# Adding the relative bias in the row maximum's pass on VectorE, from a tile in query order, in place of a matmul that flips it

## The chip, the cores and the metric

One core of a Trainium2 chip runs the kernel. The metric is device time in microseconds of one execution. Engines are called as in the profile: PE is the matrix engine (PEld its weight loads), DVE is VectorE, ACT is ScalarE, POOL is GpSimd, SP the sync engine that issues most DMAs.

## What is computed

One inference step of a one-layer decoder trunk: a norm with per-sequence shift, scale and gate, one projection to q, k, v and u, an attention head group and a state-space (S5) group beside each other, an output projection, and a mixture of experts. The change touches the attention of the prompt alone (512 tokens, 8 heads of 64). Its reference, cut to what matters:

```python
for w, r in zip(WINDOWS, DILATIONS):            # (128, 1), (512, 4), (2048, 16)
    bias = bias_tab[t5_bucket(jnp.clip(j, 0, steps) * r)]
    s = jnp.einsum('bnqrhd,bnkrhd->bnrhqk', qr, kb) + bias[None, None, None]
    s = jnp.where(mask[None, :, None, None], s, -jnp.inf)
    m = jnp.max(s, axis=-1)
    p = jnp.exp(s - m[..., None])
    ...
return merge_branches(ms, dens, nums)
```

The three branches share keys, so the kernel forms one dense causal row for each query: score plus g(query - key), where g holds, for a head and a distance, the learned bias and the logarithm of how many branches contain that distance (or -1e30 where none does). A row's softmax over that sum is the merged result.

## The kernel before, in words

All data is f32. An instruction stream is written out by hand for each engine; streams meet through counting semaphores. In order of time: the modulation matmuls (L1543), the z projection (L1623, L1606), the decode bias (L1635), the decode S5 input (L1643), the **attention stage** (L1651 to L1687), then the S5 recurrence with the decode attention woven in, the output projection (L1849), the routing and the experts (L1944, L1963).

The bias values. PE and VectorE make `gsb` (8 heads x 640 distances, line 223). ACT stores it to DRAM as `g_d` (L713, semaphore `gst`). For each head, SP loads a tile `toep[:, h % 2, :]` of 128 x 512 (L433 to L440) whose row p begins at element 640 h + p of `g_d`: row p is g shifted by p, and this runs against the order of the queries in a block. Two such tiles exist; the load for head h >= 2 waits until the scores of head h - 2 are done (`S`). At h = 2 SP also issues two tiles of the decode key cache.

The attention stage is 32 steps `st`, one for each head and each block of 128 queries (`qt` = 0 to 3); a step's row holds m = 128 (qt + 1) keys. Its parts, two steps apart in each stream:

- **scores** (PE, L1651): q times k for 64 rows into PSUM bank `st % 2` (L1657), and on top a second matmul (L1659) of the constant `flip` (the identity with its rows reversed) with the bias tile, which puts the bias rows into query order and adds them. In the profile each of the two shows as a pair (x2), as an f32 matmul does.
- **row_max** (VectorE, L1118): reduces the PSUM bank to the row maximum (L1122), negates it (L1123), and signals `sm`.
- **exponential** (ACT, L744 to L752): exp of the PSUM bank with the negated maximum, into `Sb[:, st % 2, :]`, with the row's sum; signals `P`.
- **probs_t** (PE, L1662): transposes `Sb` in blocks of 128 into another bank (in the profile L1532); signals `pt`. ACT copies it to `PTs` (L756).
- **pv** (PE, L1671): the transposed blocks with v, 64 columns each (L1675). **head_out** (VectorE, L1125) divides by the row's sum (L1129, L1132).

PE's order is scores(st), probs_t(st - 1), pv(st - 2); VectorE's is row_max(st), head_out(st - 2); ACT's is the exponential of st, then the copy for st. Scores(st) wait for `P` of two steps back, because the bank is read by that exponential.

Behind the stage ACT squares the attention rows (L760); GpSimd then issues, among others, a zero fill of `y_d` (L598) and the store of `out_ssm_s` (L601). VectorE's decode softmax (L1226 to L1237) waits for that store, as it reuses the states' space; it adds a bias and takes the maximum in one instruction, `tensor_tensor_reduce` (L1232, L1234).

Of the kernel before, what the change touches and what calls it, by code (L numbers as in the profile page):

```python
# [12 lines left out]
F32 = mybir.dt.float32  # L13
U32 = mybir.dt.uint32
I32 = mybir.dt.int32
ALU = mybir.AluOpType
ACT = mybir.ActivationFunctionType
AX = mybir.AxisListType

P = 128  # L20
D = 1024
KD = D // P
SEQ = 512
# [6 lines left out]
QT = SEQ // P  # L30
ORDER3 = (0, 1, 2, QT, 3)
HEADS, DH = 8, 64
# [120 lines left out]
def build(nc, I, O):  # L153
    ctx = ExitStack()
    with ctx:
        _build(nc, I, O, ctx)

def _build(nc, I, O, ctx):
    B0 = 16512  # L160

    def at(name, shape, off, dt=F32):
        assert off % 32 == 0 and B0 + off + 4 * int(np.prod(shape[1:])) <= 229368, name
        return nc.alloc_sbuf_tensor_at(name, shape, dt, offset=B0 + off)

    def sem(name):
        return ctx.enter_context(nc.semaphore(name))
# [22 lines left out]
    def cst(name, rows=P):  # L190
        a, b = CCOL[name]
        return const[0:rows, a:b]
# [3 lines left out]
    def small(name, cols, rows=P, dt=F32):  # L196
        t = at(name, [rows, cols], sm_at[0], dt)
        sm_at[0] += (4 * cols + 31) // 32 * 32
        assert sm_at[0] <= HT, name
        return t  # L200
# [8 lines left out]
    stat = small("stat", 64)  # L209
# [14 lines left out]
    toep = at("toeplitz", [P, 2, SEQ], HT)  # L224
    qkT = at("qkT", [P, 8, NTOK], QK)
# [23 lines left out]
    Sb = at("Sb", [P, 2, SEQ], W + 10240)  # L249
# [63 lines left out]
    ps = nc.alloc_psum_tensor("ps", [P, 8, 512], F32)  # L313

    mod_d = nc.dram_tensor("mod_d", [N_ADA, P, P], F32).ap()
    g_d = nc.dram_tensor("g_d", [HEADS, 640], F32).ap()
    h2_d = nc.dram_tensor("h2_d", [NTOK, D], F32).ap()
    y_d = nc.dram_tensor("y_d", [NTILE * P, D], F32).ap()

# [3 lines left out]
    def s(name):  # L324

        if name not in made:
            made[name] = sem("s_" + name)
        return made[name]
# [4 lines left out]
    s_toep = [sem(f"toep_full{i}") for i in range(2)]  # L333
# [43 lines left out]
    def _(sp):  # L377
# [13 lines left out]
        def item(i):  # L391

            if i >= R1:
                used(sp, i - R1)
            r = ring[i % R1]
            if i < IT_WIN:
                c = i - IT_ADA
                dst, src = r[:, :].rearrange("p (k n) -> p k n", k=KD), ada_v[:, :, 512 * c:512 * (c + 1)]
            elif i < IT_OH:
                c = i - IT_WIN  # L400
                dst, src = r[:, :].rearrange("p (k n) -> p k n", k=KD), win_v[:, :, 512 * c:512 * (c + 1)]
            elif i == IT_OH:
                dst, src = r[0:BUCKETS + 1, 0:TDEC * DK], I["oh_decode"]
            elif i < IT_WO:
                g, m = divmod(i - IT_KV, 8)
                n = 4 * g + m % 4
                dst, src = r[:, 0:4 * CK], I["cache_v" if m >= 4 else "cache_k"][n]
            else:
                c = i - IT_WO
                dst, src = r[:, :].rearrange("p (k n) -> p k n", k=KD), wo_v[:, :, 512 * c:512 * (c + 1)]  # L410
            sp.dma_start(dst, src).then_inc(rfull[i % R1], 16)
# [16 lines left out]
        for i in range(IT_OH, IT_KV + 2):  # L428
            item(i)

        sp.wait_ge(s("gst"), 16)
        sp.wait_ge(s("z"), 24)
        for h in range(HEADS):  # L433
            if h == 2:
                item(IT_KV + 2)
                item(IT_KV + 3)
            if h >= 2:
                sp.wait_ge(s("S"), QT * (h - 1))
            sp.dma_start(toep[:, h % 2, :], bass.AP(g_d.tensor, 640 * h, [[1, P], [1, SEQ]]))\
                .then_inc(s_toep[h % 2], 16)  # L440
        for i in range(IT_KV + 4, N_ITEMS):
            item(i)
# [30 lines left out]
        for u in range(2):  # L473
            for w, dst, src in expert(u, u):
                m = 3 * u + w
# [199 lines left out]
    def _(act):  # L675
        o = Order(act, s("act_order"))

        def f(out, in_, func, **kw):
            return nc.scalar.activation(out, in_, func, **kw)  # L679
# [26 lines left out]
        for n in range(8):  # L706
            act.wait_ge(s("btT"), n + 1)
            b, q = n // 4, n % 4
# [6 lines left out]
        for c in range(4, N_ADA):  # L715
            j = c - 4
            if j < NT:
# [3 lines left out]
                  accum_out=stat[0:w, j:j + 1]).then_inc(s("sq"), 1)  # L721
# [10 lines left out]
        for z in range(12):  # L732
            kind, c = divmod(z, 4)
            act.wait_ge(s("z"), 2 * z + 1)
            dst = qkT[:, 4 * kind + c, 0:HALF] if kind < 2 else uT[:, c, 0:HALF]
            f(dst, ps[:, z % 2, 0:HALF], ACT.Copy, scale=DH ** -0.5 if kind == 0 else 1.0).then_inc(s("za"), 1)
        act.wait_ge(s("za"), 12)
        act.wait_ge(s("zd"), 12)
        act.wait_ge(s("ve"), NT)
# [4 lines left out]
        for st in range(HEADS * QT):  # L744
            qt = st % QT
            m = P * (qt + 1)
            act.wait_ge(s("sm"), st + 1)
            if st >= 2:
                act.wait_ge(s("rd"), st - 1)
                act.wait_ge(s("pt"), st - 1)  # L750
            f(Sb[:, st % 2, 0:m], ps[:, st % 2, 0:m], ACT.Exp, bias=stat[:, 26 + st % 2:27 + st % 2],
              accum_out=stat[:, 28 + st % 2:29 + st % 2]).then_inc(s("P"), 1)  # L752
            act.wait_ge(s("pt"), st + 1)
            if st >= 2:
                act.wait_ge(s("pv"), st - 1)
            f(PTs[:, st % 2, 0:m], ps[:, 2 + st % 2, 0:m], ACT.Copy).then_inc(s("ptr"), 1)  # L756
# [81 lines left out]
        for p, j in enumerate(ORDER3):  # L838
# [5 lines left out]
            if p >= 2:  # L844
# [4 lines left out]
              accum_out=stat[0:w, j:j + 1]).then_inc(s("sq"), 1)  # L849
# [106 lines left out]
    def _(dve):  # L956
        o = Order(dve, s("dve_order"))
        v = nc.vector
# [77 lines left out]
        for j in range(NT):  # L1036
# [3 lines left out]
            if j >= 2:  # L1040
# [3 lines left out]
                op0=ALU.mult, op1=ALU.mult).then_inc(s("hA"), 1)  # L1044
# [73 lines left out]
        def row_max(st):  # L1118
            h, qt = divmod(st, QT)
            b, m = st % 2, P * (qt + 1)  # L1120
            dve.wait_ge(s("S"), st + 1)
            o(v.tensor_reduce(stat[:, 24 + b:25 + b], ps[:, b, 0:m], AX.X, ALU.max))  # L1122
            ts_(stat[:, 26 + b:27 + b], stat[:, 24 + b:25 + b], -1.0, None, ALU.mult).then_inc(s("sm"), 1)  # L1123

        def head_out(st):  # L1125
# [9 lines left out]
        for st in range(NST + 2):  # L1135
            if st < NST:
                row_max(st)
            if st >= 2:
                head_out(st - 2)
# [200 lines left out]
        for p, j in enumerate(ORDER3):  # L1340
# [3 lines left out]
            if p:  # L1344
# [3 lines left out]
                op0=ALU.mult, op1=ALU.mult).then_inc(s("hA"), 1)  # L1348
# [175 lines left out]
    def _(pe):  # L1524
        t_ = nc.tensor
        mm = t_.matmul
# [46 lines left out]
        for n in range(8):  # L1573
            b, q = n // 4, n % 4
# [20 lines left out]
        for it in range(N_WIN):  # L1595
# [3 lines left out]
            if it == 2:  # L1599
                for j in range(NT):  # L1600
# [3 lines left out]
                    for k in range(KD):  # L1604
                        if j < QT:
                            ins = mm(ps[:, 2 + j % 2, :], hT[:, k, tok(j)], r[:, 512 * k:512 * (k + 1)],  # L1606
                                     start=k == 0, stop=k == KD - 1)
# [8 lines left out]
            for c in range(4):  # L1616
# [3 lines left out]
                for n, out in enumerate((ps[:, zi % 2, 0:HALF], ps[:, 6 + zi % 2, 0:HALF])):  # L1620
                    cols = slice(HALF * n, HALF * (n + 1))
                    for k in range(KD):
                        ins = mm(out, r[:, 512 * k + P * c:512 * k + P * (c + 1)], hT[:, k, cols],  # L1623
                                 start=k == 0, stop=k == KD - 1)
# [8 lines left out]
        for b, (c0, c1) in enumerate(((0, 512), (512, DK))):  # L1633
            for t in range(TDEC):
                ins = mm(ps[:, 2 + b, 0:c1 - c0], padT[:, t, :], r[0:BUCKETS + 1, DK * t + c0:DK * t + c1],  # L1635
                         start=t == 0, stop=t == TDEC - 1)
# [4 lines left out]
        for n in range(2):  # L1641
            for t in range(STT):
                ins = mm(ps[:, 5 + n, NS * t:NS * (t + 1)], bt[n][:, t, :], uT[:, t // 4, SEQ:NTOK],  # L1643
                         start=True, stop=True)
# [6 lines left out]
        def scores(st):  # L1651
            h, qt = divmod(st, QT)
            rows = slice(64 * (h % 2), 64 * (h % 2) + 64)
            if st >= 2:
                pe.wait_ge(s("P"), st - 1)
            m = P * (qt + 1)
            mm(ps[:, st % 2, 0:m], qkT[rows, h // 2, P * qt:m], qkT[rows, 4 + h // 2, 0:m], start=True, stop=False)  # L1657
            pe.wait_ge(s_toep[h % 2], 16 * (h // 2 + 1))
            mm(ps[:, st % 2, 0:m], cst("flip"), toep[:, h % 2, SEQ - m:SEQ], start=False, stop=True)\  # L1659
                .then_inc(s("S"), 1)  # L1660

        def probs_t(st):  # L1662
# [16 lines left out]
        for st in range(NST + 2):  # L1679
            if st < NST:  # L1680
                scores(st)
            if 1 <= st <= NST:
                probs_t(st - 1)
            if st == 2:
                pe.wait_ge(s("buS"), 1)
            if st >= 2:
                pv(st - 2)  # L1687
# [108 lines left out]
        for q in range(4):  # L1796
            for n, r_ in ((n, r_) for n in range(2) for r_ in range(4)):
                t = 4 * q + r_
                ins = mm(ps[32 * r_:32 * r_ + 32, 7, NS * q:NS * (q + 1)], ct[n][:, t, :], hs[n][:, NS * t:NS * (t + 1)],
                         start=n == 0, stop=n == 1, tile_position=(0, 32 * r_))  # L1800
# [115 lines left out]
        for k in range(2):  # L1916
            for j in range(NT):
                ins = mm(ps[:, 2, 0:NTILE], slot1h[:, k, j, :], tt[:, k, j, :], start=k + j == 0,
                         stop=(k, j) == (1, NT - 1))
# [163 lines left out]
```

## Time and profile before

| what | value |
|---|---|
| timed runs | 1109.52, 1108.87 and 1143.79 us |
| their median | 1109.52 us |
| span of the profiled execution, first to last instruction | 1138.1 us |
| own time of the profiled execution | not listed apart; of the timed runs only 1143.79 is above its span, by 5.7 us |
| PE, DVE, ACT, POOL busy, share of the span | 80%, 33%, 14%, 18% |
| chain of work that ended last, by engine | PE 65%, DVE 14%, DMA 11%, issue 4%, SPq 4% |
| chain, by lines of the stage | L1659 3%, L1657 3%, L1675 2% |

How to read it: "busy" is the time in which an engine had an instruction running. The chain is followed back from the last instruction to whatever released each step, so a line's share in it is what it contributes to the end. The granted clock of PE is given as a share of 2.4 GHz; it was 1.00 or 0.50 in every stretch used here, and a mean in between is a stretch with both. A row of a group reads: line, engine, operation, output <- inputs, shapes, count | busy us, mean ns of one | idle time of the engine just before, and what ended it.

### The profile page before, as it was taken

How to read it: one execution, taken by the hardware profiler on the slowest of the kernel's cores; microseconds unless marked ns; L12 is line 12 of the kernel's file. 1: busy time of each engine (PE TensorE's matmuls, PEld its weight loads, DVE VectorE, ACT ScalarE, POOL GpSimd, SP SyncE). 2: the span in 40 equal slices, each digit the busy share in tenths (PEclk: the TensorE clock that was granted, in tenths of full speed). 3: DMA queues.
4: the chain of work that ended last, by engine and by line, in shares of the span. 5: the costliest groups of instructions: out<-in, count | busy, mean ns of one | idle time of the engine just before them, and what ended most of it. 6: DMA issues, size and time to landing. Idle time of an engine off the chain costs nothing.

```text
span 1138.1 us, 11619 instructions
## 1 busy us (share of the span) xinstructions
PE 914.7 (80%) x4582; PEld 544.7 (48%) x4582; DVE 378.3 (33%) x790; ACT 162.5 (14%) x346; POOL 205.6 (18%) x311
## 2 busy tenths in 40 slices
PE   2525999999999665756769839999999999998920
PEld 2425884875666553543325434444444444444410
DVE  3021233112223989997126350111111111110118
ACT  1212000002224011011302100111111101111023
POOL 1234000014000466675100000000000000000043
PEclk9967999965569878778789758999999999999975
DMA  9969301160000936060343485498998999899252
GB/s 316 381 196 391 148 18 64 66 231 19 9 19 11 267 163 259 1 259 28 137 121 135 168 294 200 172 346 309 345 349 312 339 348 340 310 352 343 83 190 82
DMA packets 91428, 231.09 MB, mean 203 GB/s; under 512 B 3436, under 2 KB 12812, under 8 KB 89173
## 3 DMA queue, kind: packets, MB, share of 16 engines
q1 hardware_dynamic: 78630, 195.69, 47.8%
q0 software_dynamic: 5840, 21.12, 5.7%
q10 hardware_dynamic: 6912, 13.65, 3.2%
q8 instruction: 31, 0.51, 0.2%
q14 instruction: 15, 0.12, 0.0%
HBM read 213.37 MB, written 21.27 MB: 206 GB/s over the span
## 4 chain that ended last, share of the span: by engine, by line
PE 65%; DVE 14%; DMA 11%; issue 4%; SPq 4%; POOL 2%; ACT 1%; ACTq 0%; DVEq 0%; POOLq 0%
PE ps L1944 22%; PE ps L1963 11%; PE ps L1623 8%; DMA ring<-in_ada_w 5%; PE ps L1849 4%; PE ps L1532 4%; PE ps L1659 3%; PE ps L1657 3%; DMA out_ssm_s<-sample_states 3%; PE ps L1606 2%; PE ps L1675 2%; DVE s_xi L1169 2%; DMA ring<-in_w_in 2%; DVE s_gi L1182 2%; DVE s_gr L1180 2%
## 5 line engine op out<-in xcount | busy, mean ns | idle before, releaser
L1944 PE MATMUL ps<-ering,xgT 128*128 128x512 f32 x576 | 255.4, 597 | 5.0 <-ACT xgT L679 3.9
L1944 PEld LDWEIGHTS ps<-ering,xgT 128*128 128x128 f32 x576 | 108.8, 192 | 135.6 <-issue 133.3
L1963 PE MATMUL ps<-ering,aT 128*128 128x512 f32 x288 | 126.8, 593 | 3.1 <-ACT aT L679 3.1
L1623 PE MATMUL ps<-hT,ring 128*128 128x272 f32 x384 | 90.4, 399 | 1.9 <-DMA ring<-in_w_in 1.9
L1963 PEld LDWEIGHTS ps<-ering,aT 128*128 128x128 f32 x288 | 53.5, 190 | 64.8 <-issue 61.2
L1623 PEld LDWEIGHTS ps<-hT,ring 128*128 128x128 f32 x384 | 74.1, 193 | 17.9 <-issue 2.5
L645 POOL DMA_INDIRECT xg<-h_d,gidx x18 | 17.0, 943 | 338.8 <-PE ps L1532 305.0
L1849 PE MATMUL ps<-ring,mixT 128*128 128x512 f32 x128 | 63.5, 658 | 9.4 <-DVE pt L1314 9.1
L1543 PE MATMUL ps<-ring,silu_c 128*32 128x128 f32 x768 | 33.5, 347 | 43.3 <-DMA ring<-in_ada_w 42.6
L1453 DVE SCALAR_TENSOR_TENSOR a_s<-a_t,ps 128x512 f32<-128x512 f32 x18 | 12.4, 688 | 119.6 <-ACT a_t L679 119.6
L1543 PEld LDWEIGHTS ps<-ring,silu_c 128*32 128x32 f32 x768 | 29.6, 142 | 46.7 <-issue 32.5
L1464 DVE COPY ysb<-ps 128x512 f32<-128x512 f32 x18 | 12.4, 692 | 116.1 <-PE ps L1963 116.1
L1849 PEld LDWEIGHTS ps<-ring,mixT 128*128 128x128 f32 x128 | 26.8, 213 | 44.4 <-issue 34.0
L1457 DVE SCALAR_TENSOR_TENSOR a_t<-a_s,ps 128x512 f32<-128x512 f32 x18 | 12.4, 687 | 102.6 <-PE ps L1944 102.6
L1759 PE MATMUL ps<-uT,bt_re 128*128 128x128 f32 x128 | 24.8, 354 | 17.1 <-DVE s_tb L1166 17.1
L1659 PE MATMUL ps<-toeplitz,const 128*128 128x128 f32 (+3 forms) x64 | 38.4, 695 | 0.0
L1657 PE MATMUL ps<-qkT 64*128 64x128 f32 (+3 forms) x64 | 38.3, 692 | 0.0
L1122 DVE TENSOR_REDUCE stat<-ps 128x1 f32<-128x128 f32 (+3 forms) x32 | 15.7, 491 | 57.8 <-PE ps L1659 57.8
L1759 PEld LDWEIGHTS ps<-uT,bt_re 128*128 128x128 f32 x128 | 21.5, 254 | 22.3 <-DVE s_tb L1166 21.0
L679 ACT ACTIVATE xgT<-ps 128x512 f32<-128x512 f32 x18 | 10.7, 597 | 139.7 <-PE ps L1532 138.0
L1675 PEld LDWEIGHTS ps<-vrow,PTs 128*128 128x128 f32 x160 | 29.5, 265 | 1.2 <-issue 0.8
L1675 PE MATMUL ps<-vrow,PTs 128*128 128x64 f32 x160 | 29.7, 334 | 0.1
(357 smaller groups left out, 1180.3 us busy)
## 6 DMA issues: line engine op xcount, KB each, us to landing
ering<-in_w_gate SPq DMA_DIRECT2D x18, 2048.0 KB, 14.6
ering<-in_w_up SPq DMA_DIRECT2D x18, 2048.0 KB, 20.2
ering<-in_w_down SPq DMA_DIRECT2D x18, 2048.0 KB, 9.8
ring<-in_ada_w SPq DMA_DIRECT2D x12, 2048.0 KB, 19.8
ring<-in_cache_k SPq DMA_DIRECT2D x8, 1792.0 KB, 9.9
ring<-in_cache_v SPq DMA_DIRECT2D x8, 1792.0 KB, 14.3
y_d<-ysb ACTq DMA_DIRECT2D x18, 512.0 KB, 8.2
ring<-in_w_in SPq DMA_DIRECT2D x4, 2048.0 KB, 18.3
```

Source lines behind the costliest of these rows:

```text
L1169: tt_(xi[b][:, :, :], xi[b][:, :, :], tb[:, :, :], ALU.subtract).then_inc(s("xadd"), 1)
L1180: v.tensor_tensor_scan(gr[b][:, r, :], m, xr[b][:, r, :], 0.0 if k == 0 else car[:, t:t + 1], ALU.mult, ALU.add)
L1532: return mm(out, lhsT=in_, rhs=ident[0:n, 0:n], start=True, stop=True, is_transpose=True)
L1543: ins = mm(ps[32 * j:32 * j + 32, c % 2, 0:P], cS[:, k, :], r[:, 512 * k + P * j:512 * k + P * (j + 1)], start=k == 0, stop=k == KD - 1, t ...
L1623: ins = mm(out, r[:, 512 * k + P * c:512 * k + P * (c + 1)], hT[:, k, cols], start=k == 0, stop=k == KD - 1)
L1657: mm(ps[:, st % 2, 0:m], qkT[rows, h // 2, P * qt:m], qkT[rows, 4 + h // 2, 0:m], start=True, stop=False)
L1659: mm(ps[:, st % 2, 0:m], cst("flip"), toep[:, h % 2, SEQ - m:SEQ], start=False, stop=True)\
L1675: ins = mm(ps[:, 4 + qt, DH * h:DH * (h + 1)], PTs[:, st % 2, P * kt:P * (kt + 1)], vrow[:, kt, DH * h:DH * (h + 1)], start=kt == 0, stop= ...
L1759: ins = mm(ps[:, 5 + n, CH * r_:CH * (r_ + 1)], bt[n][:, 4 * q + r_, :], uT[:, q, CH * k:CH * (k + 1)], start=True, stop=True)
L1849: ins = mm(ps[:, 2 * half + n, :], mixT[:, k, tok(j)], r[:, 512 * k:512 * (k + 1)], start=k % 4 == 0, stop=k % 4 == 3)
L1944: ins = mm(ps[:, 2 * w + u, :], xgT[:, u, k, :], r[:, 512 * k:512 * (k + 1)], start=k == 0, stop=k == KD - 1)
L1963: ins = mm(ps[:, 6 + n, :], aT[:, u, c, :], r[:, D * c + 512 * n:D * c + 512 * (n + 1)], start=c == 0, stop=c == 3)
```

## The change

The flip matmul goes. VectorE adds the bias with the maximum: one `tensor_tensor_reduce` reads the scores from PSUM and the bias tile from SBUF, writes the sum to `Sb`, and leaves the row maximum. The exponential then reads `Sb` and writes it in place. So that the bias tile is in query order, its row p now begins at element 127 - p of the head's 640. [...] Semaphores move accordingly: the loads wait for `g2` in place of `gst`, and for `sm` in place of `S`; VectorE waits for the tile and for `pt` of two steps back; the scores wait for `sm` of two steps back in place of `P`.

```diff
+    g2_d = nc.dram_tensor("g2_d", [P, HEADS * 640], F32).ap()
...
-        sp.wait_ge(s("gst"), 16)
+        sp.wait_ge(s("g2"), 16)
...
             if h >= 2:
-                sp.wait_ge(s("S"), QT * (h - 1))
-            sp.dma_start(toep[:, h % 2, :], bass.AP(g_d.tensor, 640 * h, [[1, P], [1, SEQ]]))\
+                sp.wait_ge(s("sm"), QT * (h - 1))
+            sp.dma_start(toep[:, h % 2, :], bass.AP(g2_d.tensor, 640 * h + P - 1, [[HEADS * 640 - 1, P], [1, SEQ]]))\
                 .then_inc(s_toep[h % 2], 16)
...
             f(dst, ps[:, z % 2, 0:HALF], ACT.Copy, scale=DH ** -0.5 if kind == 0 else 1.0).then_inc(s("za"), 1)
+            if z == 0:
+                act.wait_ge(s("gst"), 16)
+                act.dma_start(g2_d, bass.AP(g_d.tensor, 0, [[0, P], [1, HEADS * 640]])).then_inc(s("g2"), 16)
...
-            f(Sb[:, st % 2, 0:m], ps[:, st % 2, 0:m], ACT.Exp, bias=stat[:, 26 + st % 2:27 + st % 2],
+            f(Sb[:, st % 2, 0:m], Sb[:, st % 2, 0:m], ACT.Exp, bias=stat[:, 26 + st % 2:27 + st % 2],
...
             dve.wait_ge(s("S"), st + 1)
-            o(v.tensor_reduce(stat[:, 24 + b:25 + b], ps[:, b, 0:m], AX.X, ALU.max))
+            dve.wait_ge(s_toep[h % 2], 16 * (h // 2 + 1))
+            if st >= 2:
+                dve.wait_ge(s("pt"), st - 1)
+            o(v.tensor_tensor_reduce(out=Sb[:, b, 0:m], in0=ps[:, b, 0:m], in1=toep[:, h % 2, SEQ - m:SEQ], scale=1.0,
+                                     scalar=-3.0e38, op0=ALU.add, op1=ALU.max, accum_out=stat[:, 24 + b:25 + b]))
...
             if st >= 2:
-                pe.wait_ge(s("P"), st - 1)
+                pe.wait_ge(s("sm"), st - 1)
             m = P * (qt + 1)
-            mm(ps[:, st % 2, 0:m], qkT[rows, h // 2, P * qt:m], qkT[rows, 4 + h // 2, 0:m], start=True, stop=False)
-            pe.wait_ge(s_toep[h % 2], 16 * (h // 2 + 1))
-            mm(ps[:, st % 2, 0:m], cst("flip"), toep[:, h % 2, SEQ - m:SEQ], start=False, stop=True)\
+            mm(ps[:, st % 2, 0:m], qkT[rows, h // 2, P * qt:m], qkT[rows, 4 + h // 2, 0:m], start=True, stop=True)\
                 .then_inc(s("S"), 1)
```

## Rows read from the trace of the kernel before

**Rows 1.** Cores: span of the core, mean granted clock.

```profile
core 0: 1138.1 us, clock 0.855
```

**Rows 2.** Page, part 2: granted PE clock in 40 equal slices, in tenths.

```profile
PEclk9967999965569878778789758999999999999975
```

**Rows 3.** Stretches: length, busy time by engine (instructions), PEclk, DMA share, GB/s.

```profile
230.50:233.80 3.30, 3.30 (x9) 1.37 (x9) 0.27 (x1) 0.17 (x1) 1.65 (x9) 1.00 0.71 120
234.00:239.30 5.30, 5.30 (x8) 1.98 (x6) 0.00 (x0) 0.91 (x1) 1.55 (x4) 0.50 1.02 386
...
253.20:270.10 16.90, 16.90 (x43) 10.16 (x44) 5.18 (x18) 4.47 (x14) 14.48 (x34) 0.50 0.07 16
...
320.80:332.80 12.00, 12.00 (x28) 6.39 (x28) 2.33 (x10) 1.90 (x6) 0.00 (x0) 0.50 0.00 0
332.90:366.00 33.10, 30.60 (x162) 20.71 (x160) 13.60 (x56) 14.19 (x40) 0.00 (x0) 1.00 0.07 17
```

**Rows 4.** Chain of waits in a half-clock head: start us, us, what.

```profile
313.68 2.00 PE ps L1659 x2
315.69 0.64 PE ps L1532 x3
...
317.80 0.72 PE ps L1659 x2
...
321.69 1.15 PE ps L1659 x2
...
326.24 1.58 PE ps L1659 x2
...
330.56 2.00 PE ps L1659 x2
```

**Rows 5.** Chain of waits in a full-clock head.

```profile
341.07 1.07 PE ps L1659 x2
...
344.02 0.66 PE ps L1532 x4
...
345.93 0.63 PE ps L1659 x2
...
348.34 0.84 PE ps L1659 x2
...
350.63 1.07 PE ps L1659 x2
```

**Rows 6.** Timeline of DVE in the decode softmax.

```profile
402.76 1.09 DVE L1232 CUSTOM_DVE_ANT_0 dP<-ps,dbias 128x896 f32<-128x896 f32 x1 [3.84 <-DMA out_ssm_s<-sample_states]
403.78 0.08 DVE L1232 DVE_READ_ACCUMULATOR2_ANT dstat<- 128x1 f32 x1
403.90 0.19 DVE L1234 CUSTOM_DVE_ANT_0 dP<-ps,nbias 128x32 f32<-128x32 f32 x1
```

**Rows 7.** Groups of DVE and ACT by line and shape, whole span.

```profile
L1169 DVE TENSOR_TENSOR s_xi<-s_xi,s_tb 128x512 f32<-128x512 f32 x16 | 23.8, 1486 | 0.0
...
L1163 DVE TENSOR_TENSOR s_xr<-ps,cosT 128x512 f32<-128x512 f32 x16 | 10.8, 678 | 9.4 <-PE ps L1759 9.4
...
L1122 DVE TENSOR_REDUCE stat<-ps 128x1 f32<-128x512 f32 x8 | 5.5, 692 | 22.0 <-PE ps L1659 22.0
...
L679 ACT ACTIVATE Sb<-ps,stat 128x512 f32<-128x512 f32 x8 | 5.5, 687 | 0.7 <-DVE stat L1129 0.6
...
L679 ACT ACTIVATE dP<-dP,dstat 128x928 f32<-128x928 f32 x2 | 2.1, 1068 | 24.9 <-DVE dstat L1237 24.9
```

**Rows 8.** DMA issues, 80 to 380 us: count, KB each, median us to landing.

```profile
y_d<-in_zero POOLq DMA_DIRECT2D x1, 4096.0 KB, 30.7
toeplitz<-g_d SPq DMA_DIRECT2D x8, 256.0 KB, 3.3
...
out_v<-vrow ACTq DMA_DIRECT2D x1, 1024.0 KB, 18.3
```

**Rows 9.** Chain of waits behind the stage.

```profile
370.76 31.86 DMA out_ssm_s<-sample_states
```

## The prediction

> **What bounds the kernel now.** I read the page first, then stretches with their clock, then the chain of waits. The span is 1138.1 us [rows 1], yet two of the three timed runs are near 1109 and only the third, 1143.79, lies above it. An execution of 1109 us cannot have a span of 1138, so the profile shows an execution of the long kind. I take its own time as 1143.8, that is the span and 5.7 around it. Where did it lose its 29 to 34 us against the others? The row of the granted clock answers: it drops to about half behind the ninth slice (28.5 us each) and comes back in the twelfth [rows 2]. That is the attention stage that the diff touches. The table by stretch makes it exact [rows 3]: at full clock (2.4 GHz) until 233.8; at half (1.2 GHz) from 234 on; still at half through the stage's first 79 us although PE is busy without a gap (16.90 of 16.90 us a head); at full again from 332.9 to the end of the stage at 366. The fall came inside the decode bias matmuls L1635, which use 33 rows of the array. The rise came straight behind the 512-column scores, L1657 and then L1659 [rows 3, 4].
>
> In the half-clock part the chain consists of PE alone, and one head repeats every 330.56 - 313.68 = 16.88 us [rows 4]. At full clock a head takes 350.63 - 341.07 = 9.56 us, and there the chain leaves PE once a head, behind the 512-column score, to wait for the maximum and the exponential [rows 5]. VectorE and ScalarE have 5.2 and 4.5 us of work in the 16.9 us of the first head [rows 3], so neither is near its limit.
>
> **The change part by part.** *Removed: the flip matmul L1659*, 32 times, four widths a head. At half clock each costs 0.72, 1.15, 1.58 and 2.00 us on the chain [rows 4], 5.45 a head, and no wait stands between them, so all of it goes: 16.88 - 5.45 = 11.43 us a head. At full clock three of the four lie on the chain (0.63, 0.84, 1.07; the 128-column one passes under the wait for the exponential) [rows 5]: 9.56 - 2.54 = 7.02.
>
> *Which clock will the stage have?* This decides more than the removed work does. What enters is unchanged: L1635 and the 32-column L1643, through which the clock was at half [rows 3]. What goes is half of that 512-column pair behind which the stage's one rise came. What stays (scores on 64 rows, transposes, PV pieces of 64 columns) ran for 79 us at half without bringing it back, even together with L1659. I take half clock for the whole stage. The other end, full clock from the first head, is the first rival.
>
> *Added on VectorE: the bias add with the maximum* instead of the reduction. The trace has the same operation in the decode softmax: L1232, PSUM plus SBUF, 1.09 us for 896 columns and 0.19 for 32, each followed by an accumulator read of 0.08 [rows 6]. A line through the two gives 0.69 for 512 columns, where the reduction took 0.692 [rows 7]; with the read it is some 0.05 us more. From below: a gain I exclude, since it reads more than the reduction did. From above: another two-tensor operation, L1169, averaged 1.486 for 512 [rows 7], but with both inputs in SBUF and GpSimd at work, while L1163, with one input in PSUM like ours, stayed at 0.678 in the same stage [rows 7]. I take 0.05 more. At half clock it is hidden: behind a 512-column score PE still has transposes, PV and the next head's first score, from 315.69 to 317.80, 2.1 us on the chain [rows 4], and the way from the score's end over maximum and exponential to the transposes took 344.02 - 342.14 = 1.9 us [rows 5], 1.95 with the added 0.05. If the operation took 1.49 instead, 0.6 us a head would show behind this score (1.9 + 0.8 - 2.1) and some of the 384-column step's; I put 0.8: 8 x 0.8 = 6.4.
>
> *Moved: the exponential* now reads SBUF in place of PSUM. It took 0.687 at 512 columns [rows 7]; the decode one reads SBUF and took 1.068 for 928 columns [rows 7], so per column no more. Between -0.1 and +0.1 us, hidden at half clock; I take nothing. Its buffer's wait (pt of two steps back) is met before the new VectorE instruction is reached, because PE issues those transposes ahead of the score that VectorE waits for. PE's wait for sm two steps back in place of P is met earlier than before and gains nothing, since PE itself waits for that same P one instruction group earlier, in the transposes.
>
> *Added: the copy of g to 128 rows* on ACT's queue after its first z eviction, 2.5 MB from DRAM to DRAM. ScalarE pays one issue in a stretch where it only evicts. The similar broadcast y_d from zero moved 4 MB in 30.7 us [rows 8], so this one needs about 19; it is issued with the first of the 24 z halves, over 100 us ahead of the stage's start at 253.2 [rows 3], and first needed by the bias loads just before that. It shares the queues with w_in tiles that were issued before it. I cost it at nothing; if that cover failed, L1623 would wait for the rest of a w_in tile, a few us at most.
>
> *Moved: the bias tile loads.* Eight of 256 KB, as before; each lands 3.3 us after issue [rows 8]. From the third on they now wait for the maximum (sm) of the head two back, not for its matmul, about 1 us later, with a whole head (11.4 us) until needed; queued behind that wait on SP are only the later bias tiles, and after the last one the cache tiles, which wait for decode keys anyway. Their source rows now lie 20 KB apart in DRAM; the third rival prices that.
>
> *Behind the stage* the chain runs through the 31.86 us that out_ssm_s waits in its queue from 370.76 [rows 9]. It is issued when the attention squares are done, so it moves with the stage's end; VectorE idles 3.84 us for it [rows 6], which covers a slow start of the recurrence stage at half clock.
>
> **The sum.** New stage: 8 x 11.43 = 91.4, and 1.4 for the last step, whose maximum and exponential (0.69 each) [rows 7] have no matrix work above them: 92.8 us. Before, the profiled stage took 366.0 - 253.2 = 112.8 [rows 3]. That is -20.0: 1143.8 becomes 1123.8. If instead almost nothing lies around the span (the median runs explained by a rise behind the first head's 512-column pair, 67 us earlier, which saves 67 x (1 - 9.56/16.88) = 29.1), the sum is 1138.1 - 20.0 + 0.5 = 1118.6. Between them I take **1122**. Against the median run this is 12 us *longer*: there the old stage, at full clock for most of its length, took some 79 to 84 us, with more work than the new one at half.
>
> **Rivals.** *A: the clock comes up.* The first part of the Trainium skill's page "TensorE: Matmul & The Clock Gate" says that activity releases the throttle; the trace's 79 us of busy PE at half speak against taking this plainly. As a mechanism of this kernel: PE has no idle time in the new stage at half clock either, and if the clock rises behind what stays as it rose behind the 512-column pair, a head falls to 7.02. From the first head: about 58.5 us, 34 less than forecast, 1088; after two heads: 2 x 11.43 + 6 x 7.02 + 1.4 = 66.4, 1096; late: up to 1118. For it: PE's gapless row. Against: what went is what PE did before the stage's one rise. *B: VectorE paces.* The operation takes 1.49 us at 512: +6.4, 1128. For it L1169, against it L1232 and L1163. *C, the slower side: bias tiles come late.* Rows 20 KB apart land more slowly than rows 4 bytes apart. If a landing takes the 18.3 us of out_v [rows 8] rather than 3.3, each of six heads waits 18.3 - 11.4 = 6.9: +41, 1163. It decides from 11.4 us of landing and passes 2% slower from 13. Against it: same bytes and packet size, and a DMA share of 0.07 or less in the stage [rows 3].
>
> **Numbers.** Forecast 0.70, A 0.17, B 0.08, C 0.05. The forecast's own range is 1114 to 1130. To leave out no more than two in ten I take 1100 to 1131, which holds B and the late part of A. A difference of 2% (1087 and 1132 against the median of 1109.5) is about what a measurement of this kernel can tell from no change. Faster by more: only A from the very first head, 0.05. Slower by more: C, and the upper tail of forecast and B, 0.10. Within 2%: 0.85.
>
> **What would show it.** Right: granted clock 0.50 through the whole stage; heads 11.4 us apart; PE without idle time; the new VectorE rows at 0.69 and 0.08; no wait for toeplitz; timed runs close together, for the stage no longer depends on where a rise falls. Wrong: clock 1.00 anywhere between L1657's first and last (A); PE waiting for the exponential at half clock (B); VectorE idle ended by a DMA of toeplitz (C).

## The result, and the profile after

The changed kernel takes 1124.19 us, the median of four runs from 1120.70 to 1125.82. Against the runs of the kernel before on the same chip the ratio is 1.0125, with a 95% interval of 1.010 to 1.015: 1.25% longer, which is no change at the bound of 2%. The forecast was 1122 with a range of 1100 to 1131. The kernel before ran anywhere between 1105 and 1159 us in its other executions here, the longer ones at a lower mean granted clock (0.827 at 1159.42 against 0.877 at 1104.95), and the comparison takes those near the short end.

The cores' view of the kernel after, which answers to [rows 1], and the granted clock from its page, which answers to [rows 2]:

```profile
core 0: 1118.9 us, clock 0.844
```

```profile
PEclk9668999965556877777889659999999999999975
```

This profiled execution took 1120.70 us, so 1.8 us lie around its span. The profile of before had a span of 1138.1, so the two executions are 19.2 us apart, and the forecast for that distance was 20.0. The clock row shows where the stage is: it begins at 252.6 us, in the tenth slice, and the clock is about half from there to the end of the stage, where before it came back in the twelfth slice.

The table by stretch of the kernel after, over the stage alone (length, busy time of PE, PEld, DVE, ACT and POOL with instructions, granted clock, DMA share, GB/s), which answers to [rows 3]:

```profile
252.60:318.78 66.18, 65.45 (x202) 43.68 (x202) 23.11 (x112) 21.75 (x66) 14.89 (x34) 0.50 0.07 20
318.78:330.97 12.19, 12.19 (x40) 8.26 (x39) 4.03 (x20) 4.04 (x13) 0.00 (x0) 0.50 0.08 22
330.97:351.70 20.73, 19.76 (x65) 13.95 (x65) 6.23 (x30) 6.55 (x20) 0.00 (x0) 0.50 0.00 1
```

The clock is 0.50, that is 1.2 GHz, in every part of the stage. PE is busy for 97.40 of 99.10 us and the clock still does not rise. The stage took 112.8 us before and was forecast at 92.8. The middle row is one head, and its chain of waits (start us, us, what) answers to [rows 4]:

```profile
318.78 2.00 PE ps L1665 x2
320.78 0.83 PE ps L1540 x3
...
323.08 1.04 PE ps L1540 x4
...
326.45 0.40 PE ps L1540
326.85 1.60 PE ps L1681 x8
328.45 1.58 PE ps L1665 x2
330.03 0.62 PE ps L1540 x2
...
330.97 2.00 PE ps L1665 x2
```

L1665 are the scores, L1540 the transposes, L1681 the products with v. The pieces left out are PE's as well, so nothing else ends last. The scores keep their old lengths (2.00 and 1.58 at 512 and 384 columns) and the flip matmuls are gone, but the three-block transposes take 0.83 us where they took 0.64 in [rows 4].

The groups of VectorE and ScalarE in the stage, by shape (busy us, mean ns of one, then idle us before them and what ended it), answer to [rows 7]:

```profile
L680 ACT ACTIVATE Sb<-Sb,stat 128x512 f32<-128x512 f32 x8 | 5.7, 712 | 0.0
L1129 DVE CUSTOM_DVE_ANT_0 Sb<-ps,toeplitz 128x512 f32<-128x512 f32 x8 | 5.5, 692 | 13.2 <-PE ps L1665 13.2
...
L1129 DVE DVE_READ_ACCUMULATOR2_ANT stat<- 128x1 f32 x32 | 2.7, 83 | 0.0
```

The bias add with the maximum takes 0.692 us, what the reduction alone took. Its idle time ends with PE, not with a load of a bias tile. The DMA issues from 80 to 365 us (count, KB each, median us to landing) answer to [rows 8]:

```profile
g_d<-g_d ACTq DMA_DIRECT2D x1, 2560.0 KB, 13.0
toeplitz<-g_d SPq DMA_DIRECT2D x8, 256.0 KB, 2.7
```

### The profile page after: what moved, and what is told of

It reads as the page before. It is cut to its first block, busy times and chain, and to the rows that moved or that the text cites. A ratio compares the mean times of both kernels' runs of the same rounds, so it can differ in the third digit from the quotient of the medians.

```text
span 1118.9 us, 11556 instructions
## 1 busy us (share of the span) xinstructions
PE 901.9 (81%) x4518; PEld 543.7 (49%) x4518; DVE 380.2 (34%) x822; ACT 162.5 (15%) x346; POOL 204.9 (18%) x311
## 4 chain that ended last, share of the span: by engine, by line
PE 66%; DVE 16%; DMA 8%; issue 4%; SPq 4%; POOL 2%; ACT 1%; ACTq 0%; DVEq 0%; POOLq 0%
PE ps L1950 22%; PE ps L1969 11%; PE ps L1631 8%; PE ps L1540 5%; DMA ring<-in_ada_w 5%; PE ps L1855 4%; PE ps L1665 4%; PE ps L1681 3%; PE ps L1614 2%; DVE s_gr L1188 2%; DVE s_xi L1177 2%; DVE s_gi L1190 2%; DMA ring<-in_w_in 2%; SPq L454 2%; PE ps L1651 1%
## 5 line engine op out<-in xcount | busy, mean ns | idle before, releaser
L1855 PE MATMUL ps<-ring,mixT 128*128 128x512 f32 x128 | 61.1, 637 | 10.0 <-DVE pt L1322 9.8
L1665 PE MATMUL ps<-qkT 64*128 64x128 f32 (+3 forms) x64 | 45.5, 816 | 0.0
L1681 PEld LDWEIGHTS ps<-vrow,PTs 128*128 128x128 f32 x160 | 38.3, 336 | 0.0
L1681 PE MATMUL ps<-vrow,PTs 128*128 128x64 f32 x160 | 37.2, 400 | 0.0
L680 ACT ACTIVATE ysb<-ps 128x512 f32<-128x512 f32 x18 | 10.7, 597 | 129.0 <-PE ps L1969 129.0
L680 ACT ACTIVATE a_t<-ps 128x512 f32<-128x512 f32 x18 | 10.7, 597 | 119.8 <-PE ps L1950 119.8
## 6 DMA issues: line engine op xcount, KB each, us to landing
ering<-in_w_gate SPq DMA_DIRECT2D x18, 2048.0 KB, 14.5
```

The costliest lines, as they stand in the source:

```text
L1681: ins = mm(ps[:, 4 + qt, DH * h:DH * (h + 1)], PTs[:, st % 2, P * kt:P * (kt + 1)], vrow[:, kt, DH * h:DH * (h + 1)], start=kt == 0, stop= ...
L1855: ins = mm(ps[:, 2 * half + n, :], mixT[:, k, tok(j)], r[:, 512 * k:512 * (k + 1)], start=k % 4 == 0, stop=k % 4 == 3)
```

## The experiments

**The flip matmul put back.** The changed kernel, with PE's old work: the 32 flip matmuls accumulate on the scores again, while VectorE still adds the bias.

```diff
-            mm(ps[:, st % 2, 0:m], qkT[...], qkT[...], start=True, stop=True)\
+            mm(ps[:, st % 2, 0:m], qkT[...], qkT[...], start=True, stop=False)
+            pe.wait_ge(s_toep[h % 2], 16 * (h // 2 + 1))
+            mm(ps[:, st % 2, 0:m], cst("flip"), toep[:, h % 2, SEQ - m:SEQ], start=False, stop=True)\
                 .then_inc(s("S"), 1)
```

> The changed kernel with the flip matmul left on PE as before, on top of the scores; VectorE, ScalarE and all DMAs as in the changed kernel. (Values change: the bias is added twice, once in turned order.) Theory clock (the change loses what it saves because the stage then never gets back to 2.4 GHz): PE's stream is that of before, so the granted clock reaches 1.00 inside the stage, in the first heads in most executions; heads of 9.5 us from there, and 1105 to 1115 us, or up to 1145 where the rise comes late. 32 more matmuls and yet about 12 us less than the changed kernel. Theory VectorE (the new bias-and-maximum pass and the exponential from SBUF set the stage's pace): the added matmul time comes on top of the changed kernel's heads of 12.2 us, at least 1124 us and up to 1160. On the transposes: if their longer first piece (0.40 where before had 0.21) comes from following a 64-row matmul directly, it goes back to 0.21 here at half clock.

Measured: 1109.64 us (four runs, 1108.93 to 1110.11). With 32 matmuls more on the engine that bounds the stage, the kernel is 14.5 us *faster* than without them. The table by stretch of this run and then its chain (L1665 scores, L1667 flip, L1540 transposes):

```profile
252.00:266.50 14.50, 14.50 (x36) 8.15 (x36) 4.17 (x16) 2.63 (x9) 10.54 (x25) 0.50 0.00 0
266.50:330.00 63.50, 61.14 (x310) 40.64 (x310) 26.33 (x133) 28.40 (x81) 4.37 (x10) 1.00 0.09 26
```

```profile
257.54 0.21 PE ps L1540
...
261.65 2.00 PE ps L1665 x2
263.66 2.00 PE ps L1667 x2
265.66 0.64 PE ps L1540 x3
...
273.15 1.05 PE ps L1665 x2
...
282.76 1.05 PE ps L1665 x2
```

The clock comes back behind the first head's 512-column pair, and from there a head takes 282.76 - 273.15 = 9.61 us. The two 2.00 pieces are at half clock; the same score takes 1.05 at full. So in this run what the flip matmuls cost is repaid by the clock that comes back with them. They allow that return and do not force it. The kernel before, with the same matmuls on PE, took 1104.95 to 1159.42 us in seven executions beside this run, six of them above 1130 at mean granted clocks of 0.827 to 0.860, against 0.877 in the shortest, which fits a late return. An estimate: the 54.5 us between its ends are near the 8 x (16.88 - 9.56) = 58.6 [rows 4, 5] between a stage all at half clock and one all at full, so in the longest it probably hardly came back at all. Why it came back early in all four executions with the flip kept is open. The transposes are at 0.21 and 0.64 again, still at half clock, as soon as a flip matmul stands ahead of them.

**Scores over all 128 rows.** As many instructions as in the changed kernel, but each score product takes both heads' rows of its pair.

```diff
-            mm(ps[:, st % 2, 0:m], qkT[rows, h // 2, P * qt:m], qkT[rows, 4 + h // 2, 0:m], start=True, stop=True)\
+            mm(ps[:, st % 2, 0:m], qkT[:, h // 2, P * qt:m], qkT[:, 4 + h // 2, 0:m], start=True, stop=True)\
```

> The changed kernel with the score matmul taken over all 128 rows of q and k in place of the head's 64. (Values change: each score also gets the product of the other head of the pair.) Same count of instructions and columns on every engine. Theory clock: more of the array is at work in the stage, the clock comes up to 1.00 in it; heads of 7.0 to 7.4 us from there, a stage of 60 to 75 us in place of 99, 1085 to 1100 us. Theory VectorE: nothing on VectorE changes, heads stay near 12.2 us whatever the clock, 1120 to 1126. If the clock stays at 0.50 here too, neither is told apart, but the 64-row rule of the transposes is: their first piece then goes from 0.40 to 0.21, heads to 11.4, and about 1118.

Measured: 1085.86 us (1084.43 to 1087.24), 38 less than the changed kernel. Its table by stretch and the part of its chain at half clock:

```profile
253.00:261.30 8.30, 7.44 (x23) 4.77 (x23) 4.20 (x17) 3.15 (x10) 6.24 (x15) 0.50 0.00 0
261.30:312.00 50.70, 43.13 (x269) 31.12 (x269) 28.07 (x142) 29.39 (x86) 8.75 (x20) 1.00 0.12 32
```

```profile
257.27 0.43 PE ps L1540 x2
...
258.01 1.81 PE ps L1665 x2
259.83 0.65 PE ps L1540 x3
```

No instruction was added, PE is busy for *less* of the time (43.13 of 50.70 us), and the clock is at 1.00 from 261.3. What differs is the number of rows in the score products. It also changes the lengths at half clock: the 512-column score takes 1.81 instead of 2.00, and two transposes take 0.43 instead of 0.62. Rows and the cover of the weight loads (explained further down) thus change together here.

**VectorE's and ScalarE's part alone.** Flip matmul out, and the plain reduction and the exponential from PSUM as before, with the scores waiting for the exponential again. Bias and mask are left out.

```diff
-            o(v.tensor_tensor_reduce(out=Sb[:, b, 0:m], in0=ps[:, b, 0:m], in1=toep[...], ...))
+            o(v.tensor_reduce(stat[:, 24 + b:25 + b], ps[:, b, 0:m], AX.X, ALU.max))
...
-            f(Sb[:, st % 2, 0:m], Sb[:, st % 2, 0:m], ACT.Exp, ...)
+            f(Sb[:, st % 2, 0:m], ps[:, st % 2, 0:m], ACT.Exp, ...)
...
-                pe.wait_ge(s("sm"), st - 1)
+                pe.wait_ge(s("P"), st - 1)
```

> The changed kernel with the plain reduction as before in place of the bias-and-maximum pass, and the exponential from PSUM as before; the flip matmul stays out. (Values change: the relative bias and the mask are left out.) Theory clock: PE's stream is that of the changed kernel, the clock stays at 0.50, heads of 12.2 us, 1124 within 2 us. Theory VectorE: the stage gets shorter by what the new pass and exponential cost, heads below 12.0, at least 5 us less, 1118 or below.

Measured: 1124.65 us (1123.22 to 1126.08), the changed kernel's time. The groups of this run:

```profile
L1127 DVE TENSOR_REDUCE stat<-ps 128x1 f32<-128x512 f32 x8 | 5.5, 691 | 13.2 <-PE ps L1662 13.2
L680 ACT ACTIVATE Sb<-ps,stat 128x512 f32<-128x512 f32 x8 | 5.5, 682 | 0.0
```

The added operand costs VectorE nothing (692 against 691 ns; the accumulator read of 83 ns that follows mostly overlaps it), and reading SBUF instead of PSUM costs ScalarE 30 ns. Neither reaches the end at half clock.

**The copy of g left out.** In the changed kernel ACT copies `g_d` to 128 identical rows, `g2_d`, and a tile's row p is read from copy p. Here the tiles come straight from `g_d` with rows 4 bytes apart, so the bias rows stand in turned order.

```diff
-            if z == 0:
-                act.wait_ge(s("gst"), 16)
-                act.dma_start(g2_d, ...).then_inc(s("g2"), 16)
...
-        sp.wait_ge(s("g2"), 16)
+        sp.wait_ge(s("gst"), 16)
...
-            sp.dma_start(toep[:, h % 2, :], bass.AP(g2_d.tensor, 640 * h + P - 1, [[HEADS * 640 - 1, P], [1, SEQ]]))\
+            sp.dma_start(toep[:, h % 2, :], bass.AP(g_d.tensor, 640 * h, [[1, P], [1, SEQ]]))\
```

> The changed kernel without the copy of g to 128 rows, the bias tiles loaded straight from the one row of g as before. (Values change: the bias rows are in turned order.) Theory clock: the copy is hidden and the loads are early either way, 1124 within 2 us, heads of 12.2 us. Theory loads (the copy delays w_in tiles, or the tiles come later from rows 20 KB apart): some us less, the z matmuls L1631 end earlier by as much.

Measured: 1125.33 us (1123.08 to 1127.25). The copy and the new tile rows cost nothing. Its tiles land in 3.3 us, against 2.7 with rows 20 KB apart: here the far rows were the quicker ones.

**The clock brought up ahead of the stage.** Is it enough to enter the stage at full clock? The same six products were put ahead of the changed kernel and of the kernel before.

```diff
+        for n in range(6):
+            mm(ps[:, n % 2, :], cst("flip"), qkT[:, 4, 0:SEQ], start=True, stop=True)
         pe.wait_ge(s("dbias"), 1)
```

> The changed kernel with six products of 512 columns over 128 rows (the flip matrix with the keys, written to the banks of the scores and overwritten) just ahead of the first head, whose result nobody reads. Theory A, the way in decides: behind the six the clock is at 1.00 and stays there through the stage; heads take 7.0 to 7.4 us, as in the run with 128-row scores, and the time is 1124.2 - 8 x 5.1 = 1083 plus up to 12 us for the six at half clock, 1083 to 1097. Theory B, the stage's own work decides: the clock falls back to 0.50 in the first or second head, heads take 12.2 us, and the time is 1124 to 1136.

Measured: 1130.18 us (1127.88 to 1132.99), ratio to before 1.019 [1.017, 1.022]. Theory B held. The table by stretch from the first head on, the 512-column score in the chain (L1667), and PE's timeline before it (L1540 transposes):

```profile
264.00:265.40 1.40, 1.38 (x7) 0.70 (x7) 0.54 (x2) 0.86 (x4) 1.32 (x4) 1.00 0.00 0
265.40:266.80 1.40, 1.40 (x3) 0.27 (x3) 0.53 (x5) 1.00 (x3) 1.32 (x4) 0.71 0.00 0
...
272.90:350.00 77.10, 77.10 (x243) 52.34 (x241) 25.44 (x129) 25.21 (x76) 0.00 (x0) 0.50 0.06 17
```

```profile
265.44 1.43 PE ps L1667 x2
```

```profile
263.65 0.33 PE L1540 MATMUL ps<-const,Sb 128*128 128x128 f32 x1 [0.68 <-ACT Sb L680]
```

The clock was up, and it fell inside the first head's 512-column score, though PE had no idle time there (1.40 of 1.40 us): that score took 1.43, between 1.05 and 2.00. PE had waited 0.68 us for the first exponential, up to 263.65. That pause is not the likely cause, for with 128-row scores PE idles 7.57 of 50.70 us at 1.00. The clock did not return, through 77.10 us without idle time. So in this kernel the stage's own work holds the clock down, and entering at full clock does not help.

> The kernel before with the same six products ahead of its first head. Theory clock: the spread of the kernel before (1105 to 1159 in eleven executions) is the time in its first heads until the clock comes back; with the six ahead it is back at once, heads take 9.56 us from the first one, and all runs lie within 1098 to 1112. Rival, the spread has another place: the runs spread over 1105 to 1160 as before, with up to 12 us on top.

Measured: 1111.07 us (1107.45 to 1114.71); the kernel before beside it ran from 1107.52 to 1138.80 in seven runs. In the chain the 512-column scores are 9.56 us apart from the first head on:

```profile
265.54 1.05 PE ps L1659 x2
...
275.10 1.05 PE ps L1659 x2
```

The highest of the four lies 2.7 us above the expected span of times, the median inside it. With the flip matmuls in, the clock stays in this profile once it is there. This fits the reading that the kernel before loses its time in the longer executions until the clock comes back, and its own profile shows that for one of them [rows 3]. The times alone do not show it: five of the seven executions without the six products were within 1107.52 to 1110.47 as well, so four short ones out of four can be chance.

**The changed kernel with queries padded to 128 rows.** If 64 rows are the cause, zeros in the other 64 must do, and the result stays as it was.

```diff
+    qz = at("q_padded", [P, 2, SEQ], HT + 4096)
...
+            rows = slice(64 * (h % 2), 64 * (h % 2) + 64)
+            sp.dma_start(qz[rows, h % 2, :], qkT[rows, h // 2, 0:SEQ]).then_inc(s_toep[h % 2], 16)
...
+        for i in range(2):
+            o(pool.memset(qz[64 - 64 * i:128 - 64 * i, i, :], 0.0))
...
-            mm(ps[:, st % 2, 0:m], qkT[rows, h // 2, P * qt:m], qkT[rows, 4 + h // 2, 0:m], start=True, stop=True)\
+            mm(ps[:, st % 2, 0:m], qz[:, h % 2, P * qt:m], qkT[:, 4 + h // 2, 0:m], start=True, stop=True)\
```

> The changed kernel with the scores taken over 128 rows and nothing of the result changed: SyncE copies each head's queries, behind the load of its bias tile, to one of two buffers whose other 64 rows are zero, and the product runs over these 128 rows and those of both heads' keys. Theory clock: the rows that a product takes decide, whatever is in them; the clock is at 1.00 from the first head, heads take 7.0 to 7.5 us, transposes start with a piece of 0.21 us at half clock, and the time is that of the run with 128-row scores, 1084 to 1092. Rival, the data decide: with half of the rows zero the clock stays at 0.50, heads take 11.4 us (the transposes' first pieces alone are won back), 1116 to 1120. Rival, the copies of the queries come late at the start of a head: 1 to 3 us per head on top of 1086, 1094 to 1110.

Measured: 1087.25 us (1086.41 to 1089.47), ratio to before 0.981 [0.979, 0.983], which is 21 us less, and 37 less than the changed kernel. Its table by stretch, a head of its chain (L1550 transposes, L1693 products with v, L1139 the bias add), and the copies of its queries:

```profile
251.97:260.30 8.33, 6.60 (x22) 3.81 (x22) 4.91 (x22) 3.62 (x11) 6.52 (x16) 0.63 0.00 0
260.30:312.00 51.70, 44.17 (x277) 32.21 (x278) 27.60 (x139) 29.57 (x86) 8.46 (x19) 1.00 0.16 47
```

```profile
276.70 0.84 PE ps L1693 x8
...
278.28 0.56 DVE Sb L1139
...
279.94 0.56 PE ps L1550 x3
...
281.77 0.66 PE ps L1550 x4
...
283.83 0.84 PE ps L1693 x8
```

```profile
q_padded<-qkT SPq DMA_DIRECT2D x6, 128.0 KB, 3.1
```

A head takes 283.83 - 276.70 = 7.13 us and the clock is at 1.00 from 260.3 on, within the first head. The copies of the queries land within half a head and end no wait in this chain. Now the chain leaves PE twice a head, for 1.7 us up to the transposes at 279.94 and for 1.3 us up to those at 281.77. The new VectorE instruction lies on it, so at full clock the next thing to shorten is the way from the score over maximum and exponential to the transposes. This version beats both kernels. What the padding shows is that the values in the other 64 rows do not matter for the clock. It does not tell the rows from the weight loads, which 128-row scores cover as well.

## Why the prediction was right, and where it was not

**The clock (the choice that decided): right.** The stage stayed at 0.50 from end to end. The reason given, that what stays had run for 79 us without bringing the clock back, rested on one execution, whose flip matmuls ran through the same 79 us. It is now shown by more: with the flip matmuls back the clock returns behind the first head, with full rows in the scores it returns without them, and with 64-row scores alone it falls even where it entered at 1.00. That the scores are the piece that decides the prediction did not say. The Trainium skill ("TensorE: Matmul & The Clock Gate", What's actually happening) says that activity releases the throttle. If activity is read as PE's busy time, the rows differ: 97.40 us busy of 99.10 at 1.2 GHz, and 43.13 busy of 50.70 at 2.4. The measurement decides.

**The flip matmuls: the mechanism was right, the size was not.** "No wait stands between them, so all of it goes: 16.88 - 5.45 = 11.43 us a head" is the step that failed. A head took 12.19. All 5.45 us of L1659 went, but 0.76 came back in the transposes: 0.40, 0.62, 0.83 and 1.04 us for one to four blocks, where the chain of the run with the flip kept shows 0.21 and 0.64 for one and three. Each step's first transpose is 0.19 to 0.20 later, eight heads are 6.1 us, and with the last step the stage came out at 99.1 instead of 92.8. The timelines of PEld show why, first before, then after (start us, us, engine line):

```profile
313.61 0.50 PEld L1659 LDWEIGHTS ps<-toeplitz,const 128*128 128x128 f32 x2 [1.50 <-issue]
314.63 0.23 PEld L1532 LDWEIGHTS ps<-const,Sb 128*128 128x128 f32 x1 [0.52 <-issue]
```

```profile
318.71 0.50 PEld L1665 LDWEIGHTS ps<-qkT 64*128 64x128 f32 x2
320.71 0.50 PEld L1540 LDWEIGHTS ps<-const,Sb 128*128 128x128 f32 x3 [1.50 <-issue]
```

Before, the transposes' first weight load ran at 314.63, beneath the 128-row flip matmul that ended at 315.69 [rows 4]. After, the matmul ahead is the 64-row score, and the load starts only at 320.71, where that score ends (320.78 in the chain) and its own matmul begins. Before, the flip matmul itself stood behind the score and carried that uncovered load (its load at 313.61, with PEld idle for 1.50 ahead of it, where the score ends at 313.68). So the removal took the matmul away and handed its load to the next in line. The first two experiments bear this out from both sides: a 128-row matmul ahead of the transposes, flip or score, and they are short again. The 64-row score's own load is late in the same way, at 318.71 behind a 128-row product and only 0.07 us before the score begins; over 128 rows the 512-column score took 1.81 instead of 2.00. The Trainium skill (the same page, The mechanism) says that a weight load is pulled ahead where its rows don't conflict with the matmul in flight, or into a spare weight buffer. The trace agrees beneath 128-row matmuls, where only the spare buffer fits, as the rows are the same; beneath a 64-row one a load for 128 rows was never seen to start early in these views.

**The time around the span: wrong.** I took 5.7 us from the one long run, and it is 1.8 to 1.9 in every profiled execution whose time and span are both listed. The profile of before was thus an execution of about 1139.9, none of those listed. From there the forecast would have been 1119.9, against the 1120.70 measured for the profiled run. That run is the shortest of the four; the others, up to 1125.82, have a lower mean granted clock (0.833 to 0.838 against 0.844), and no trace shows where. So the 1122 came near the median of 1124.19 with a base that was 3.9 too high. The bound that I had put at 1118.6 was the nearer one.

**The sum: close, partly by luck.** Expected for the span -20.0, measured -19.2. The stage was 6.3 longer than forecast. Of that, 0.6 came back because it started earlier, 0.2 at the very end, and 4.7 between the stage and the end of the output projection, which I had not foreseen. The chains show the latter part, the output projection, before and then after:

```profile
548.38 7.06 PE ps L1849 x16
...
624.42 16.58 PE ps L1849 x32
```

```profile
531.39 7.07 PE ps L1855 x16
...
608.20 13.84 PE ps L1855 x32
```

It starts 17.0 us earlier than before, while the stage ended 14.3 earlier, and its last block takes 13.84 instead of 16.58; 0.8 was lost between the two. The tables by stretch give that block's granted clock, before and then after:

```profile
624.42:641.00 16.58, 16.58 (x33) 6.98 (x34) 3.64 (x6) 2.46 (x4) 0.52 (x1) 0.84 0.17 61
```

```profile
608.20:622.10 13.90, 13.90 (x34) 5.97 (x35) 4.27 (x6) 2.47 (x4) 0.52 (x1) 1.00 0.23 79
```

So this part goes with the clock again. For the S5 stage's 2.7 us one place can be seen, the decode softmax in VectorE's timeline after:

```profile
386.74 1.06 DVE L1240 CUSTOM_DVE_ANT_0 dP<-ps,dbias 128x896 f32<-128x896 f32 x1
```

It began 402.76 - 386.74 = 16.0 us earlier than in [rows 6] and had no idle time ahead of it, where 3.84 us of waiting for the store of `out_ssm_s` stood before. The wait of [rows 9] is no longer on the chain. Why the rest came earlier was not tried.

**VectorE: right**, 0.69 and 0.08 as forecast, and hidden at half clock, so rival B fell. The halving that the prediction cites from the Trainium skill was not put to the test, as no run has both sources of this instruction in SBUF. **The exponential: right**, 0.025 longer, within the bound and hidden. At full clock the new pass and the exponential together add 0.05 us a head, 9.61 with the flip kept against 9.56 before. **Copy of g and bias tiles: right that they are hidden**; the copy took 13.0 us where some 19 were forecast from the zero fill, and the tiles 2.7 instead of 3.3, so rival C fell. **Rival A** fell for this kernel. But its price at full clock, 7.02 us a head and 1088 us, is close to what the padded version took: 7.13 and 1087.25. In part this is luck: the 7.02 has one wait a head, the padded version has two and other pieces between them, and 8 x 7.02 + 1.4 is 57.6, not the 58.5 of the rival's sum. The removal is worth about what the rows promised only once the clock is kept.

## What to carry to other kernels

Before removing work from PE, look in the trace at what PE did just before the clock rose, and ask whether what remains has ever run at full clock: here a stage without its 32 matmuls, 98% busy, took 99.1 us at half clock, and the kernel with them back was 14.5 us faster. Where the remaining products use half of the rows, padding them with zeros can be worth more than the removal; here it cost one DMA of 128 KB a head and two buffers. A removed matmul may also have hidden its successor's weight load, so its duration is not all gain.

## What the runs showed of the hardware that was not expected

- A product over 64 rows left the next 128-row weight load uncovered: 0.19 to 0.20 us each at half clock, 0.76 a head.
- For the clock, rows of zeros did as well as rows of data: with half of the rows zero it was at 1.00, as with both heads' data (1087.25 against 1085.86 us).
- The clock fell from 1.00 to 0.50 within a stretch of gapless work (1.40 of 1.40 us busy, behind a pause of 0.68) and stayed at 0.50 through 77.10 us without idle time.
- `tensor_tensor_reduce` from PSUM and SBUF took 692 ns for 512 columns, the plain reduction 691: the second operand and the written output were free. The maximum took a read of 83 ns, which began at 321.44 in the changed kernel, 0.07 before the operation's end.
